# Values projected with tokens on the partitions, in one decoder layer with four attention mixers

**Trace summary.** The page is one execution under the profiler, slowest core; times in us unless marked ns, Lnnn a source line. Parts: engine busy times, 40 slices in busy tenths (PEclk is TensorE's granted clock), DMA queues, the critical chain, the costliest instruction groups (busy, mean ns, idle before and its releaser), DMA issues.

```text
span 1024.7 us, 11655 instructions
## 1 busy us (share of the span) xinstructions
PE 901.2 (88%) x4015; PEld 656.2 (64%) x4015; DVE 590.9 (58%) x951; ACT 437.8 (43%) x718; POOL 329.7 (32%) x192
## 2 busy tenths in 40 slices
PE   0798999999999999999999998169999999999950
PEld 0573777777777877777777454156677677677630
DVE  4735835658555856620555538548577577577517
ACT  0324244523445244613543021166756756756411
POOL 0240545456455746366454101430000000000066
PEclk9895899989999999989999999579999999999975
DMA  9940355525552555525534653849999999999352
GB/s 350 282 120 21 106 172 185 175 62 158 185 189 82 157 165 185 169 62 175 185 124 164 214 202 105 316 141 322 390 387 380 389 379 380 390 382 370 136 175 112
DMA packets 131880, 221.40 MB, mean 216 GB/s; under 512 B 8608, under 2 KB 70388, under 8 KB 131592
## 3 DMA queue, kind: packets, MB, share of 16 engines
q1 hardware_dynamic: 124792, 195.83, 55.7%
q10 hardware_dynamic: 4752, 16.78, 4.2%
q0 software_dynamic: 2304, 8.39, 2.2%
HBM read 206.01 MB, written 23.15 MB: 224 GB/s over the span
## 4 chain that ended last, share of the span: by engine, by line
PE 75%; DVE 7%; issue 6%; ACT 4%; DMA 3%; POOL 3%; SPq 0%; POOLq 0%; DVEq 0%; ACTq 0%
PE bank L837 11%; PE bank L576 9%; PE bank L578 9%; PE bank L577 9%; PE bank L809 6%; PE bank L810 6%; PE bank L811 6%; PE bank L713 5%; PE bank L596 2%; DMA arena<-in_w_ada 2%; PE bank L687 2%; PE bank L688 2%; PE bank L689 2%; PE bank L799 1%; PE bank L661 1%
## 5 line engine op out<-in xcount | busy, mean ns | idle before, releaser
L1482 POOL TENSOR_TENSOR wlo<-arena,whi 128x1024 fp32r<-128x1024 f32 x68 | 168.6, 2483 | 236.9 <-ACT whi L887 236.9
L576 PE MATMUL bank<-h_hi,whi 128*128 128x512 f32 x480 | 195.0, 406 | 7.8 <-DVE h_lo L1084 3.4
L578 PE MATMUL bank<-h_hi,wlo 128*128 128x512 f32 x480 | 188.5, 393 | 0.0
L577 PE MATMUL bank<-h_lo,whi 128*128 128x512 f32 x480 | 188.0, 392 | 0.0
L837 PE MATMUL bank<-arena,bc 128*128 128x512 f32 x256 | 114.3, 600 | 0.8 <-DVE bc L1394 0.8
L576 PEld LDWEIGHTS bank<-h_hi,whi 128*128 128x128 f32 x480 | 90.9, 189 | 34.1 <-issue 9.8
L1570 POOL DMA_INDIRECT arena<-y_slots,slot_i x8 | 7.7, 957 | 303.7 <-DMA y_slots<-soft 301.9
L578 PEld LDWEIGHTS bank<-h_hi,wlo 128*128 128x128 f32 x480 | 90.7, 189 | 19.9
L577 PEld LDWEIGHTS bank<-h_lo,whi 128*128 128x128 f32 x480 | 91.1, 190 | 17.4
L811 PE MATMUL bank<-w_lo,hs_hi 128*128 128x512 f32 x256 | 101.0, 394 | 0.0
L980 ACT ACTIVATE w_hi_u<-arena 128x1024 fp32r<-128x1024 f32 x64 | 62.5, 1048 | 70.8 <-PE bank L811 63.9
(11 more groups left out here) (187 smaller groups left out, 1543.6 us busy)
## 6 DMA issues: line engine op xcount, KB each, us to landing
arena<-in_w_exp_gate SPq DMA_DIRECT2D x16, 2048.0 KB, 10.8
arena<-in_w_exp_up SPq DMA_DIRECT2D x16, 2048.0 KB, 10.4
arena<-in_w_exp_down SPq DMA_DIRECT2D x16, 2048.0 KB, 10.4
arena<-in_w_ada SPq DMA_DIRECT2D x32, 512.0 KB, 3.8
arena<-in_w_merge_gate SPq DMA_DIRECT2D x32, 512.0 KB, 3.9
arena<-in_w_in SPq DMA_DIRECT2D x28, 512.0 KB, 4.0
arena<-row_bias SPq DMA_DIRECT2D x16, 640.0 KB, 4.9
arena<-in_w_ada SPq DMA_DIRECT2D x8, 1024.0 KB, 13.0
```

What stands on the lines that cost most here:

```text
L576: pe.matmul(ps[:], whi[:, slot, k, :], h_hi[:, k, :], start=(k == 0), stop=False)
L577: pe.matmul(ps[:], whi[:, slot, k, :], h_lo[:, k, :], start=False, stop=False)
L578: mm = pe.matmul(ps[:], wlo[:, slot, k, :], h_hi[:, k, :], start=False, stop=(k == KC - 1))
L1482: pool.tensor_tensor(wlo[:, slot], raw[:, slot], whi[:, slot].bitcast(F32), ALU.subtract).then_inc(lo_r, 1)
```

**Timings so far.**

| what | value |
|---|---|
| median of three runs | 1027.63 us (1023.54 to 1028.34) |
| the profiled execution: its time / its span | 1026.51 us / 1024.7 us |
| mean granted TensorE clock | 0.931 |
| PE (TensorE matmul) busy | 901.2 us, 88% |
| PEld (weight loads, which overlap PE) busy | 656.2 us, 64% |
| DVE (VectorE) busy | 590.9 us, 58% |
| ACT (ScalarE) busy | 437.8 us, 43% |
| POOL (GpSimd) busy | 329.7 us, 32% |
| chain that ended last | PE 75%, DVE 7%, issue 6%, ACT 4%, DMA 3%, POOL 3% |
| L576, L577, L578 in that chain (projections) | 9% each |

**Task.**

```python
h = x * (1.0 + sc1) + sh1                        # 512 x 1024
proj = h @ w_in[l]
q, k, v, qi, ki, wi, fl = jnp.split(proj, split_at, axis=-1)
# 16 heads of 64 channels: 4 heads for each of 4 mixers
o_a = _dsa_attention(heads(q, 0), heads(k, 0), heads(v, 0), qi, ki, wi, slopes[0])
o_b = _dilated_attention(heads(q, 1), heads(k, 1), heads(v, 1), slopes[1])
o_c = _moba_attention(heads(q, 2), heads(k, 2), heads(v, 2), slopes[2])
o_d = _forgetting_attention(heads(q, 3), heads(k, 3), heads(v, 3), fl + b_forget[l])
for m, o in enumerate((o_a, o_b, o_c, o_d)):
    gate = jax.nn.sigmoid(h @ w_merge_gate[l, m])
    term = gate * (o.reshape(B, S, MIX_WIDTH) @ w_branch[l, m])
    mixed = term if mixed is None else mixed + term
y = mixed @ w_out[l]
x = _layer_norm(DN_ALPHA * x + g1 * y, ln1_g[l], ln1_b[l])
# then a mixture of 16 experts, top 2, and a second layer norm
```

**Change tried.** For V, the 128 x 128 tiles of h are now the stationary operand and 256 value channels of both chunks the moving one. Each of the two PSUM banks gets two token tiles of 256 columns, so V leaves the banks with tokens on the partitions, and the eight transposes with their two evictions fall away. A mixer fills 22 banks instead of 24. The first bank is started when both chunks are split; both slots come free after the second. At the first softmax step the first half of a gate chunk is put ahead of the scores. Lines that only renumber the banks are left out below, but for one.

```diff
-PJN = 24
+PJN = 22
...
             def done_with(j):
-                return j + 1 if j < 6 else j + 3 if j < 14 else PJN
+                return 2 if j < 2 else j + 1 if j < 14 else PJN
...
-                for j in range(6):
+                pe.wait_ge(lo_r, CHN * n + CH0 + 2)
+                for u in range(2):
+                    ps = bank(u)
+                    for t in (2 * u, 2 * u + 1):
+                        token = slice(t * P, t * P + P)
+                        half_out = ps[:, 256 * (t % 2):256 * (t % 2) + 256]
+                        for c in range(KC):
+                            pe.matmul(half_out, h_hi[:, c, token], whi[:, 0:2, c, :], start=(c == 0), stop=False)
+                            pe.matmul(half_out, h_lo[:, c, token], whi[:, 0:2, c, :], start=False, stop=False)
+                            mm = pe.matmul(half_out, h_hi[:, c, token], wlo[:, 0:2, c, :], start=False, stop=(c == KC - 1))
+                    mm.then_inc(pj_full, 1)
+                for j in range(2, 6):
                     ps = bank(j)
                     pe.wait_ge(lo_r, CHN * n + CH0 + j + 1)
                     split_product(ps, j % RING).then_inc(pj_full, 1)
-                for j in range(2):
-                    ps = bank(6 + j)
-                    for t in range(ST):
-                        mm = pe.transpose(ps[:, t * P:t * P + P], vT[:, j, t * P:t * P + P], eye[:])
-                    mm.then_inc(pj_full, 1)
 
                 def gate_half(c, second):
 
                     if not second:
-                        ps = bank(8 + c)
+                        ps = bank(6 + c)
                         pe.wait_ge(lo_r, CHN * n + CH0 + c + 7)
                         split_product(ps, (6 + c) % RING, range(0, KC // 2))
                     else:
...
                     pair, i = divmod(q, ST)
                     if q == 0:
                         pe.wait_ge(ix_relu, IH * (ST - 1))
+                        pe.wait_ge(pj_free[0], half + 3)
+                        pe.wait_ge(pj_free[1], half + 3)
                     else:
                         pe.wait_ge(logits_r, STEPS * n + 2 * q)
                     w = P * i + P
...
                     pair, i = divmod(q, ST)
                     pe.wait_ge(probT_r, PSTEPS * n + q + 1)
                     if q == 0:
-                        pe.wait_ge(pj_free[0], half + 4)
-                        pe.wait_ge(pj_free[1], half + 4)
+                        pe.wait_ge(pj_free[0], half + 1)
+                        pe.wait_ge(pj_free[1], half + 1)
                     for j in range(i + 1):
                         for b in range(2):
                             h = 2 * pair + b
...
                     mm.then_inc(pv_done, 1)
 
                 for q in range(PSTEPS):
+                    if q == 0:
+                        gate_half(q, False)
                     scores(q)
-                    gate_half(q, False)
+                    if q:
+                        gate_half(q, False)
                     if q >= 1:
                         turn(q - 1)
                     gate_half(q, True)
...
-                for u in range(8):
+                for u in range(6):
                     act.wait_ge(pj_full, base + u + 1)
-                    if u < 6:
-                        dst, src = (vT, qT, kT)[u // 2][:, u % 2, :], pj[u % 2][:]
+                    if u < 2:
+                        dst = v_t[:, 2 * u:2 * u + 2, :].rearrange("p t n -> p (t n)")
                     else:
-                        dst = v_t[:, :, P * (u - 6):P * (u - 6) + P]
-                        src = pj[u % 2][:].rearrange("p (t n) -> p t n", t=ST)
-                    act.activation(dst, src, ACT.Copy).then_inc(pj_free[u % 2], 1)
-                    if u < 6:
-                        high(at + (u + 2) // RING * RING, u + 2)
+                        dst = (qT, kT)[u // 2 - 1][:, u % 2, :]
+                    act.activation(dst, pj[u % 2][:], ACT.Copy).then_inc(pj_free[u % 2], 1)
+                    high(at + (u + 2) // RING * RING, u + 2)
...
```

More of the change, by code:

```diff
@@ L683, in mixer @@
                 for c in range(KC):
-                    ps = bank(16 + c)
+                    ps = bank(14 + c)
                     for k in range(2):
@@ L928, in mixer @@
                         c = q - 1
-                        act.wait_ge(pj_full, base + 9 + c)
+                        act.wait_ge(pj_full, base + 7 + c)
                         act.activation(gates[:, c, :], pj[c % 2][:], ACT.Copy).then_inc(pj_free[c % 2], 1)
@@ L947, in mixer @@
                     high(at + CHN, CHN)
-                act.wait_ge(pj_free[0], half + 8)
-                act.wait_ge(pj_free[1], half + 8)
+                act.wait_ge(pj_free[0], half + 7)
+                act.wait_ge(pj_free[1], half + 7)
                 for c in range(0, KC, 2):
@@ L1194, in mixer @@
                         dve.wait_ge(gates_r, KC // 2 * n + c // 2 + 1)
-                    dve.wait_ge(pj_full, base + 17 + c)
+                    dve.wait_ge(pj_full, base + 15 + c)
                     if c >= 2:
@@ L1523, in mixer @@
                 for c in range(KC):
-                    pool.wait_ge(pj_free[c % 2], half + 9 + c // 2)
+                    pool.wait_ge(pj_free[c % 2], half + 8 + c // 2)
                     pool.tensor_tensor(mixedT[:, c, :], mixedT[:, c, :], gated[:, c % 2, :], ALU.add).then_inc(mixed_r, 1)
```

**After the run.** Slower: a run takes 1.1% more time than it did.

The changed kernel takes 1038.01 us (median of four runs, 1037.85 to 1039.55), the kernel before 1026.18 us (median of four, 1023.54 to 1028.34). The ratio is 1.0113, with a 95% interval of 1.0088 to 1.0139: slower by 11.8 us, 1.1%.

The account below looks back on a forecast made before the run. TensorE was taken as the bound, almost without a gap in the change's stage; -7.6 + 2.5 + 13.8 + 6 = +14.7 us gave 1042 us, between 1034 and 1050 with 8 chances in 10.

Parts of the forecast that it names:

- saving and narrower matmuls: Four mixers: -7.6 us for removed transposes and what stands around them, +2.5 us for narrower matmuls in Values.
- pauses: At three of four mixer starts TensorE stands 4.6 us for GpSimd's split of chunk 1: +13.8 us.
- clock: Behind each new pause at three mixer starts, lowered granted clock costs 2 us: +6 us, the least certain term.
- The saving: Between K's second chunk and first gate matmul, transposes and eviction waits go: about 1.9 us a mixer, 7.6 in four.
- The price of the narrow matmuls: Values: 96 matmuls of 256 columns at 0.12 us take 11.5 instead of 10.9 us, 0.6 a mixer, 2.5 in all.
- upper end of 1050 us: Values' narrow matmuls bound by their weight loads, 0.14 us each, would give 1050 us.
- reading of eight transposes: In the trace before, eight transposes with a weight load each took 1.04 us, 0.13 each; basis for narrow matmuls' 0.12.
- The strongest way to the other side: Later stages' slack fills with TensorE's pause, most of the 13.8 us is taken back, the 7.6 stay: about 1025 us.

**Why the prediction came out as it did.**

The forecast was 1042 us (1034 to 1050) and slower with a chance of 0.88; the kernel took 1038.0 against 1026.2, slower by 11.8 us where 14.7 were forecast. The cause is that TensorE stands for 4.6 us at three of the four mixer starts, 13.8 us. In the profiled executions, 11.4 us apart, the terms were: saving and narrower matmuls -3.8 us (forecast -5.1), pauses +13.8 (forecast 13.8), clock +1.4 (forecast 6).

**The main cause of the slowdown was seen, and its size.** The matmuls of Values use 256 channels of two weight chunks at once, so the first needs both chunks split. GpSimd splits the second one only behind its eight adds of the mixer before. The forecast read from the trace before that TensorE would stand for 4.6 us at three of four mixer starts, 13.8 us. The trace after shows 4.65 us from when it could have started, and three waits of 13.4 us in all. Three runs show it as the cause. With only that subtraction moved ahead of the adds, the changed kernel took 1017.95 us, 20.1 us less, and 0.8% less than the kernel before. With only the wait added to the kernel before, it took 1048.29 us, 21.7 us more. The same move in the kernel before, where nobody waits for that chunk, left the time as it was (1027.65 us, ratio 0.9988 to 1.0021).

**The saving held nearly, but for the first mixer.** The forecast took 1.9 us a mixer off for eight transposes, their evictions and the wait behind them, and 0.6 us on for 96 matmuls of 256 columns in place of 48 of 512. Without pause and slow clock the second mixer took 100.07 us from Values to the branch products where it took 101.20, 1.13 us less, against 1.3 forecast; the third and the fourth agree with it (1.17 and 1.09). The first gained 0.3 to 0.4 us only, with a granted clock of 0.90 to 0.92 instead of 0.98 at its end.

**The price of the narrow matmuls held.** Forecast 0.12 us each, measured 0.120 at the full clock, though each brings its own weight load. The forecast's upper end of 1050 us, by matmuls of 0.14 us bound by their weight loads, is out. The forecast's reading of eight transposes, 0.13 us each, counted the last one's end into the spacing: two of them took 0.38 us in the trace before and eight 1.04, 0.11 more for each. The Trainium skill, "TensorE: Matmul & The Clock Gate", section "LDWEIGHTS (loading the stationary operand)", gives a load as its columns over 1.2 GHz; by that, an estimate of 107 ns for 128 columns, it hides behind a matmul of 120 ns. The trace agrees: the transposes, with a load each, start 0.11 us apart, and the narrow matmuls 0.120.

**The term that was mis-sized is the clock**, forecast as 2 us at each of three pauses, +6 us, and called the least certain. Behind the pauses the loss came near that: 17, 15 and 26 matmuls 0.213 us apart instead of 0.120, 1.6, 1.6 and 2.6 us, 5.7 in all. What the forecast left out is that the lowered clock of the kernel before doesn't stay where it was. The four stretches of branch products, pauses taken off, took 55.1 us before (40.23 + 14.91) and 50.1 us after (50.63 + 13.29 - 3 x 4.6): 5 us came back there, as the granted clock was 1.00 in the third and the fourth of them instead of 0.79 and 0.89. Inside the last three mixers the changed kernel took 306.8 us with the pauses ahead of them and 300.4 us without, 6.4 us more; so in the profiled pair the clock cost some 1.4 us net, not 6. That the sum came out only 3 us too high is in part luck: the saving was forecast 1.3 us too large, which took off some of the 4.6 us too much of clock. Why the clock fell less there isn't settled: the instructions of these stretches are the same, and TensorE stood for 1.6 us ahead of each of them in both kernels. By the Trainium skill, "TensorE: Matmul & The Clock Gate", Part 1, section "What's actually happening", the lower clock is the default and activity releases it. The trace agrees behind the pauses; with the pause filled by 19 matmuls whose result nobody reads the clock stayed at 1.00 in the run that was profiled, the fastest of six, and the median was 1034.1 us, 3.9 less.

**The strongest way to the other side failed**, that later stages have slack which takes the pause up (about 1025 us). The pause passed whole to the end, in the changed kernel and in the kernel before with the wait alone.

**What to carry to other kernels.**

A matmul that takes two loaded tiles as one operand waits for the later of the two; look up who prepares that tile, and behind what work it stands in that engine's queue. Here a saving of 1.1 us in three mixers of four was real, but turned into a loss of 1.1% until a 2.4 us subtraction was moved into an idle time that lay before eight adds. Where the trace shows a stage on a bound engine without gaps, a new pause there costs its full length. What it costs beyond that, mostly by the clock, was hard to forecast: on 14 us of pause it was 1.4 us in the changed kernel and 7.8 in the kernel before with the wait alone.

**What the runs showed of the hardware that wasn't expected.**

- A pause of TensorE of 4.65 us was followed by a granted clock of 0.57 over 4.0 us. Filled with matmuls whose result nobody reads, it was followed by 1.00 (one trace, the fastest run's).
- A pause of TensorE of 1.6 us stands ahead of every stretch of branch products, and what follows it differs: a granted clock of 0.78, 0.86, 0.79 and 0.89 in the four stretches of the kernel before, 0.84, 0.85, 1.00 and 1.00 in the changed kernel. So the pause's length alone doesn't decide here, and what does stays open.
- The clock's losses shift between runs of one program and between nearly equal programs. From the output projection to the end, where all kernels here run the same instructions, the stretch took 455.5 to 460.2 us, and the kernel with the filler spread from 1025.74 to 1035.66 us. So of the 8.6 us by which the changed kernel with the moved subtraction beats the kernel before (9.0 in the profiles), only some 3.7 us lie inside the mixers' own stretches. The rest is in stretches where TensorE's instructions don't differ: 2.4 us in the first three branch products, where the granted clock was 0.86, 0.86 and 0.87 instead of 0.78, 0.86 and 0.79, and 2.7 us behind the mixers, where it was 0.92 instead of 0.91 and the same 1482 matmuls were busy for 383.7 us instead of 386.8. Why the clock was higher there isn't shown.
- Matmuls of 256 columns, each with a new 128 x 128 stationary tile in float32, start 120 ns apart at the full clock, matmuls of 512 columns 227 ns apart. So 256 columns more cost 107 ns, and about 13 ns of either spacing don't go with the columns (an estimate from these two spacings).
